# Column turning and splitting moved into three products of a two-block network kernel

## What was changed

The columns of three products (the input and the output product of layer 0, the input product of layer 1) are turned and split inside the product stage, and the separate column stages are gone. Each engine takes the column groups in a fixed place between the weight halves: in the first product three groups come ahead of the first half chunk and one behind it, in the other two the half chunk comes first. TensorE turns all groups first and then waits, before the first use of a group, until its low part is written. The first two weight chunks of layer 0 are loaded behind the inputs in the modulation stage, those of layer 1 in the stage that combines the expert results, once gather 24 of 32 has landed. The clearing and first loads of two modulation parts move from blocks of their own into the product stages. The zero fill stays in the first input product.

```diff
+class Columns:
+    def __init__(self, n_groups, first_k, source, cols, affine=None, scratch=None, before_weights=0):
...
 def split_product_stage(nc, name, psum, stream, n_tiles, operands, drain, shape, on_pool=None, on_sync=None, next_load=None,
+                        columns=None, ident=None, first_sync=None):
+        def column_groups(p):
+            if columns is None or p >= 2:
+                return range(0), range(0)
+            n, middle = columns.n_groups, half_k - columns.first_k
+            if p == 0:
+                return range(0, columns.before_weights), range(columns.before_weights, middle)
+            return range(middle, n), range(0)
...
         def _(sp):
+            if first_sync is not None:
+                first_sync(sp)
...
         def _(pe):
+            if columns is not None:
+                for j in range(columns.n_groups):
+                    for i in range(TOK // P):
+                        last = nc.tensor.transpose(psum[:, j, i * P:(i + 1) * P], columns.source(j, i), ident[:])
+                    last.then_inc(turned, 1)
+            split_to = 0
...
                     for k in range(half_k):
+                        if columns is not None and c == 0:
+                            group = min(max(half_k * p + k - columns.first_k, t), columns.n_groups - 1)
+                            if group >= split_to:
+                                pe.wait_ge(col_los, group + 1)
+                                split_to = group + 1
...
         def _(dve):
+            def column_lo(j):
+                k = columns.first_k + j
+                dve.wait_ge(col_his, j + 1)
+                full = psum[:, j, :]
+                if columns.affine is not None:
...
+                        ins = nc.vector.tensor_scalar(columns.scratch[:, j % 2, at], psum[:, j, at], scale, shift, ALU.mult, ALU.add)
...
+                nc.vector.tensor_tensor(columns.cols[1][:, k, :], full, columns.cols[0][:, k, :].bitcast(F32), ALU.subtract).then_inc(col_los, 1)
             for p in range(pieces + 2):
+                before, after = column_groups(p)
+                for j in before:
+                    column_lo(j)
                 if p < pieces:
                     dve.wait_ge(his, p + 1)
                     nc.vector.tensor_tensor(lo[:, p % 2, :, :], raw(p), hi[:, p % 2, :, :].bitcast(F32), ALU.subtract).then_inc(los, 1)
+                for j in after:
+                    column_lo(j)
...
 def first_modulation_stage(...):
             sp.dma_start(x[:, 2:4, :], i["ctx"].rearrange("(t p) d -> p t d", p=P)).then_inc(placed, 16)
+            for c in range(stream.depth):
+                stream.load(sp, c)
...
 def combine_norm_stage(...):
             vectors.loads(sp, gates_first=True)
+            sp.wait_ge(gathered[(total - 8) % depth], 16 * ((total - 8) // depth + 1))
+            for c in range(next_stream.depth):
+                next_stream.load(sp, c)
...
-            modulated_cols(nc, "h0", psum, ident, x, cols, mod_cols, 0, 1)
...
-                    part.start()
-                    split_rows_product(nc, "ab_in", psum, cols, stream, 4, proj, clear_zeros, fill_idle, ...)
+                    columns = modulated(x, cols, mod_cols, 0, 1, vectors.buf[:, 0, :].rearrange("p (a n) -> p a n", a=2), 3)
+                    split_rows_product(nc, "ab_in", psum, ident, cols, stream, 4, proj, columns, clears, fill_idle, ...,
+                                       part.first_loads)
...
-                split_transpose_stage(nc, "ab_o", psum, ident, 6, 4, ...)
-            part.start()
-            split_rows_product(nc, "ab_out", psum, cols, out_stream, 4, acc)
+            split_rows_product(nc, "ab_out", psum, ident, cols, out_stream, 4, acc, Columns(6, 2, ..., cols),
+                               on_pool=part.clear, first_sync=part.first_loads)
...
-            stream.start()
-                    modulated_cols(nc, "h1", psum, ident, x, cols, mod_cols, 1, 1)
-                    na_projections(nc, psum, cols, stream, q, k, v, bias)
+                        columns = modulated(x, cols, mod_cols, 1, 1, vectors.buf[:, 0, :].rearrange("p (a n) -> p a n", a=2), 0)
+                        na_projections(nc, psum, ident, cols, stream, q, k, v, bias, columns)
```

More of the change, by code:

```diff
@@ L232, in rows_product, with modulated, affine, split_product_stage @@
         drain, lambda c, t: (P, BANK))
-def split_product_stage(nc, name, psum, stream, n_tiles, operands, drain, shape, on_pool=None, on_sync=None, next_load=None):
+class Columns:
+    def __init__(self, n_groups, first_k, source, cols, affine=None, scratch=None, before_weights=0):
+        self.n_groups, self.first_k, self.source, self.cols = n_groups, first_k, source, cols
+        self.affine, self.scratch, self.before_weights = affine, scratch, before_weights
+def modulated(x, cols, mod_cols, layer, scale_kind, scratch, before_weights):
+    def affine(j, row):
+        return (mod_cols[:, layer, scale_kind * KD + j, row:row + 1], mod_cols[:, layer, (scale_kind - 1) * KD + j, row:row + 1])
+    return Columns(KD, 0, lambda j, i: x[:, i, j * P:(j + 1) * P], cols, affine, scratch, before_weights)
+def split_product_stage(nc, name, psum, stream, n_tiles, operands, drain, shape, on_pool=None, on_sync=None, next_load=None,
+                        columns=None, ident=None, first_sync=None):
     half_k = KD // 2
@@ L247, in split_product_stage @@
         products, v_drained, s_drained = st.sem("products"), st.sem("v_drained"), st.sem("s_drained")
+        turned, col_his, col_los, col_chain = (st.sem(k) for k in ("turned", "col_his", "col_los", "col_chain"))
         first_of = [sum(n_tiles(b) for b in range(c)) for c in range(n_chunks + 1)]
         pieces = 2 * n_chunks
+        assert columns is None or n_tiles(0) == half_k
         block = st.block()
@@ L313, in drains, with ranges, column_hi @@
                         drain(engine, c, t, psum[0:m, g % NBANKS, 0:n]).then_inc(drained, 1)
+        def ranges():
+            return [(row, slice(row * LAT, (row + 1) * LAT)) for row in range(TOK // LAT)]
         @block.scalar
         def _(act):
+            def column_hi(j):
+                to = columns.cols[0][:, columns.first_k + j, :]
+                act.wait_ge(turned, j + 1)
+                if columns.affine is None:
+                    ins = nc.scalar.activation(to, psum[:, j, :], ACT.Copy)
+                else:
+                    for row, at in ranges():
+                        scale, shift = columns.affine(j, row)
+                        ins = nc.scalar.activation(to[:, at], psum[:, j, at], ACT.Identity, scale=scale, bias=shift)
+                ins.then_inc(col_his, 1)
             for p in range(pieces + 2):
+                before, after = column_groups(p)
+                for j in before:
+                    column_hi(j)
                 if p < pieces:
@@ L327, in _ @@
         def _(dve):
+            chain = Chain(dve, col_chain)
+            def column_lo(j):
[3 more added lines that the diff above has]
+                if columns.affine is not None:
+                    if j >= 2:
+                        dve.wait_ge(col_los, j - 1)
+                    for row, at in ranges():
+                        scale, shift = columns.affine(j, row)
+                        ins = nc.vector.tensor_scalar(columns.scratch[:, j % 2, at], psum[:, j, at], scale, shift, ALU.mult, ALU.add)
+                    chain.then(ins)
+                    full = columns.scratch[:, j % 2, :]
+                nc.vector.tensor_tensor(columns.cols[1][:, k, :], full, columns.cols[0][:, k, :].bitcast(F32), ALU.subtract).then_inc(col_los, 1)
             for p in range(pieces + 2):
+                before, after = column_groups(p)
+                for j in before:
+                    column_lo(j)
                 if p < pieces:
@@ L369, in _ @@
             nc.vector.tensor_tensor(lo(j), full, hi(j).bitcast(F32), ALU.subtract).then_inc(los, 1)
[L372 to L387, removed]
 def transpose_stage(nc, name, psum, ident, n_groups, pieces, source, drain, loads=None):
@@ L527, in dve, with first_modulation_stage @@
             nc.vector.tensor_scalar(at, at, 1.0, None, ALU.add).then_inc(self.shifted, 1)
-def first_modulation_stage(nc, part, i, x, ident, cs):
+def first_modulation_stage(nc, part, i, x, ident, cs, stream):
     with Stage(nc, "mod") as st:
@@ L669, in _ @@
                 beside.dve(dve)
[L674 to L680, removed]
 def attention_stage(nc, name, psum, ident, units, score_parts, n_keys, bias, scale, values, out, dh, loads=None, on_pool=None):
@@ L2792, in _, with combine_norm_stage @@
             nc.gpsimd.tensor_tensor(x[:, 0, :], x[:, 0, :], vec[:, 1, :], ALU.add).then_inc(shifted, 1)
-def combine_norm_stage(nc, name, psum, ident, x, acc, routing, results, vectors):
+def combine_norm_stage(nc, name, psum, ident, x, acc, routing, results, vectors, next_stream):
     depth, n, vec, by_pe = 16, routing.tok_tiles, vectors.buf, 5
```

(100 more changed lines are left out.)

## What the kernel has to compute

```python
for l in range(DEPTH):
    mod = jax.nn.silu(c) @ w_mod[l] + b_mod[l]
    mod_c = jax.nn.silu(c_ctx) @ w_mod[l] + b_mod[l]
    sh1, sc1, g1, sh2, sc2, g2 = jnp.split(mod[:, None, :], 6, axis=-1)
    csh1, csc1, cg1, csh2, csc2, cg2 = jnp.split(mod_c, 6, axis=-1)
    h = x * (1.0 + sc1) + sh1
    hc = ctx * (1.0 + csc1) + csh1
    if l % 2 == 0:
        y, yc = mixer_ab(h, hc, ab_w_in[j], ...)      # h @ w_in, attention and Fourier mixing, @ w_out
    else:
        y, yc = mixer_na(h, hc, na_w_in[j], ...)      # h @ w_in, neighbourhood attention, @ w_out
    x = layer_norm(DN_ALPHA * x + g1 * y, ln1_g[l], ln1_b[l])
    ...                                               # routed experts on x, then a second norm
```

## Where the time went without the edit

| what | value |
|---|---|
| median of 3 runs | 3084.74 us (3083.55 to 3085.44) |
| span of the profiled execution | 3086.3 us |
| TensorE matmul busy | 2703.2 us, 88% of the span |
| VectorE busy | 1210.0 us, 39% |
| ScalarE busy | 857.9 us, 28% |
| mean granted TensorE clock | 0.935 of full speed |
| HBM traffic | 253 GB/s over the span |

### One profiled run, no edit

One profiled execution on the slowest core, in us unless ns is written; L12 is line 12 of the kernel. 1 busy time (PEld: TensorE's weight loads), 2 busy tenths in 40 slices (PEclk: granted clock), 3 DMA queues, 4 the chain that ended last, 5 costly groups with the idle time before them and its releaser, 6 DMA issues. The chain is left out here.

```text
span 3086.3 us, 45075 instructions
## 1 busy us (share of the span) xinstructions
PE 2703.2 (88%) x18056; PEld 1903.2 (62%) x18056; DVE 1210.0 (39%) x1954; ACT 857.9 (28%) x1256; POOL 185.0 (6%) x152
## 2 busy tenths in 40 slices
PE   4877599999997499799988959989889989898798
PEld 4766443344343287454544439977559989797698
DVE  2443532211111735322222145459545364445443
ACT  1142011111112223111111134336433354334442
POOL 0000310121001410000000000000100000000000
PEclk8998699999998799899999979999999999899899
DMA  8824699999997643389999965333344445251541
GB/s 329 337 92 165 280 383 426 404 380 379 426 393 294 248 137 157 139 334 424 410 425 425 424 250 209 150 115 137 123 162 193 167 177 199 96 187 36 222 179 75
DMA packets 111756, 778.74 MB, mean 252 GB/s; under 512 B 28088, under 2 KB 29688, under 8 KB 59224
## 3 DMA queue, kind: packets, MB, share of 16 engines
q1 hardware_dynamic: 90472, 717.79, 57.9%
q0 software_dynamic: 12432, 35.75, 3.0%
q10 hardware_dynamic: 8672, 22.71, 1.9%
HBM read 739.41 MB, written 42.61 MB: 253 GB/s over the span
## 5 line engine op out<-in xcount | busy, mean ns | idle before, releaser
L3182 PE MATMUL psum<-second_x_hi,ffn_up_hi 128*128 128x256 f32 x1408 | 401.9, 285 | 22.1 <-DVE ffn_up_lo L3291 22.1
L3182 PE MATMUL psum<-second_x_lo,ffn_up_hi 128*128 128x256 f32 x1408 | 401.3, 285 | 0.0
L3182 PE MATMUL psum<-second_x_hi,ffn_up_lo 128*128 128x256 f32 x1408 | 401.2, 285 | 0.0
L3182 PEld LDWEIGHTS psum<-second_x_hi,ffn_up_hi 128*128 128x128 f32 x1408 | 273.4, 194 | 25.0 <-DVE ffn_up_lo L3291 23.7
L3182 PEld LDWEIGHTS psum<-second_x_lo,ffn_up_hi 128*128 128x128 f32 x1408 | 273.3, 194 | 1.4
L3182 PEld LDWEIGHTS psum<-second_x_hi,ffn_up_lo 128*128 128x128 f32 x1408 | 273.1, 194 | 0.0
L1590 PE MATMUL psum<-experts_ahead_ring_up,moe_cols 128*64 128x512 f32 x1056 | 234.7, 597 | 0.0
L3259 DVE TENSOR_TENSOR ffn_up_lo<-second_ring_up,ffn_up_hi 128x4096 fp32r<-128x4096 f32 x40 | 177.0, 4425 | 110.0 <-ACT ffn_up_hi L3219 110.0
L1590 PEld LDWEIGHTS psum<-experts_ahead_ring_up,moe_cols 128*64 128x64 f32 x1056 | 73.1, 137 | 138.0 <-issue 137.2
L1954 DVE TENSOR_TENSOR experts_gated<-experts_silu,psum 128x256 f32<-128x256 f32 (+1 forms) x57 | 21.3, 374 | 326.6 <-ACT experts_silu L1740 326.6
L3219 ACT ACTIVATE ffn_up_hi<-second_ring_up 128x4096 fp32r<-128x4096 f32 x40 | 144.5, 3612 | 1.4 <-DMA second_ring_up<-in_ffn 1.4
(11 more groups left out here) (639 smaller groups left out, 5106.2 us busy)
## 6 DMA issues: line engine op xcount, KB each, us to landing
experts_ahead_ring_up<-in_experts SPq DMA_DIRECT2D x65, 2048.0 KB, 20.4
moe_ring_up<-in_experts SPq DMA_DIRECT2D x65, 2048.0 KB, 23.8
second_ring_up<-in_ffn SPq DMA_DIRECT2D x44, 2048.0 KB, 9.4
experts_ahead_ring_down<-in_experts SPq DMA_DIRECT2D x65, 1024.0 KB
moe_ring_down<-in_experts SPq DMA_DIRECT2D x65, 1024.0 KB
second_ring_down<-in_ffn SPq DMA_DIRECT2D x44, 1024.0 KB
second_ring_up<-in_attn_w_qkv SPq DMA_DIRECT2D x9, 2048.0 KB
results<-experts_y ACTq DMA_DIRECT2D x33, 512.0 KB
```

Source lines behind the costliest of these rows:

```text
L3182: last = nc.tensor.matmul(psum[:, 2 * m + kind, 0:LAT], w[:, j, k, at], h[:, k, :], start=k == 0 and which == 0, stop=k == KD - 1 and whic ...
```

## On the chip

Run time went down by 1.0%.

The kernel with the change took 3051.54 us in the median of four runs, against 3084.14 us for the kernel before (four runs). The ratio of the two is 0.9897 with a 95% interval of 0.9882 to 0.9912, so the change saves 31.8 us (27 to 36).

What follows compares the result with a forecast made beforehand. TensorE bounds most of the kernel but idles at the three changed places. Gains of 14.5 + 8.5 + 3 (net of 10.5 and a 7.5 charge) make 26, so 3084.7 - 26 = 3059 us, 8 in 10 between 3050 and 3068.

Steps and rivals of the forecast that it cites:

- First product: Input product of layer 0: starts after three column groups and half a weight chunk, by about 41 us; gain about 14.5 us.
- the zero fill behind the third weight chunk: First product: the fill still stands in the DMA queue behind the third chunk, but that chunk is issued earlier too.
- Output product: Layer 0, TensorE waits 10.3 us: half chunk beside transposes, four groups and second half under products; gain about 8.5 us.
- Neighbourhood product: Wait of 13.9 us: products begin one group after the first half chunk, then paced by VectorE; gain 10.5 us.
- Combine: 4 MB of early weights near 410 GB/s, 10 us, share DMA with the last seven gathers; 7.5 us charged.
- the step that the gathers end the combine: Combine: its end is set by the last seven gathers (3.7 MB), which share the DMA queue with the weights.
- The way to the other side: DMA queue swallows first gain, gathers lose 10 us, column waits cancel savings; near 3087 us; slower 0.01, within 0.2% 0.04.
- its three conditions: First gain swallowed by the DMA queue; gathers lose the full 10 us; column waits stretch products by as much as saved.

## Afterwards

### Why the prediction was right

The forecast was 3059 us, 26 less than before; measured were 3051.5, by the ratio 32 less, inside the stated range of 3050 to 3068 but near its lower edge. **The main cause is that TensorE no longer waits for columns it does not need yet: the first product of layer 0 started at 41.05 us instead of 55.84, after three column groups and not eight.** With all else of the change kept and the columns back in stages of their own, 3.4 of the 31.8 us were left; with the columns inside the product stage but all of them ahead of the first weight half, 12.3 us. So moving the columns into the stage gave about 9 us, and their order there about 19.

- *First product, forecast 14.5 us.* The step was: three groups at about 1.6 us and half a chunk end near 41 us, the rest runs under products. The first product started at 41.05 us instead of 55.84, 14.8 us sooner, and the stretch to its end shrank by 15.8 us; part of that last 1 us is the granted clock over the first 5 us of products, 0.66 instead of 0.53. That the zero fill behind the third weight chunk would not take this back held as well: the third chunk was issued at 51.4 us instead of 58.0.
- *Output product, forecast 8.5 us.* The step was: half a chunk is split beside the transposes, four groups and the second half under products. The stretch shrank by 10.6 us in the profiled run of the change, and by 9.0 in the traces of two variants with the same code there (one loads the neighbourhood weights later, one the first weights). TensorE's granted clock was 0.68 over the first 5 us of products before, 1.00 in the profile after and 0.66 in the two others. So about 9 us are the change's, close to the forecast; the other 1.6 came with the clock, and were luck.
- *Neighbourhood product, forecast 10.5 us.* Measured 9.1. The step was: of a wait of 13.9 us, products paced by VectorE's column groups leave about 3.4. The pacing cost just that, four waits of 3.4 us in all; the sum left out the 2.4 us that TensorE then waited for the second half chunk. The waits thus fell by 8.1 us, and the transposes began 1.0 us sooner behind the combine. The clock explains little: it was 0.70 over the first 10 us of products before, and after it was 0.83 over 10 us and 0.66 over 5 us behind the last wait, which is about 3.0 and 3.4 us lost against full speed.
- *Combine, forecast a loss of 7.5 us.* Measured 5.9, and with the weights loaded behind the last gather the combine came back from 74.8 to 69.3 us (68.9 before). The mechanism is shown; the step that the gathers end the combine was not quite right. Their last data came 9.9 us later, nearly the full 10 us of the weights' traffic, but before the change VectorE's sums ended 5.8 us behind those data and after it 1.9 us, so about 4 us of the delay did not reach the end of the combine. Traffic was little faster than the 410 GB/s reckoned with: 438 GB/s in the mean of the six 2 us slices in which both kinds of transfer ran (365 to 473).

The terms of the sum add up to 29.6 us in the trace where 26 was forecast. The trace as a whole gained 35.8; 5.5 of that is the experts stage, which took 642.4 us before and between 636.5 and 641.7 us in five traces with the changed code, a spread that the change does not explain. So the forecast of 26 was low by some 4 to 6 us and not by 10. The way to the other side, with the DMA queue eating the first gain and the products stretched, did not come about: of its three conditions only the gathers' loss of 10 us came true, and it cost the combine 5.9. Nor was its price right: by its own terms, no gain at any product and 10 us lost, it ends near 3095 us and not at 3087.

### What to carry to other kernels

When a producer stage and its consumer meet at a barrier, ask which piece the consumer needs first: here the order of the same instructions gave about 19 of 32 us. Dropping barriers and loading earlier gave about 9 us at the products by themselves, but 5.7 of these were lost where the early loads held up the gathers. An early load is worth something only once what hid its latency is gone: here 2.7 us at the first product. It is to be put where it doesn't share the DMA engines with transfers that the current stage ends on; waiting for the last gather instead of the twenty-fifth cost the next stage nothing and gave back 5.6 us. When you price a wait that is to go, look for the next wait that shows up behind it, such as the 2.4 us for the second half chunk.

### What the runs showed of the hardware

Transfers of two queues share the DMA engines: 4 MB of weights, issued while the last gathers were outstanding, delayed the last gather's data by 9.9 us, about the 10 us that this much traffic takes by itself at 410 GB/s, and the combine's end by 5.9 us. The Trainium skill, "DMA: Bandwidth & Descriptors", section "Queues, rings and completion order", says that each DMA engine takes turns between the queues that have work; the trace agrees, with both kinds of transfer in the same slices and VectorE's wait of 7.94 us for a gather that before was there.

TensorE's clock moved the output product by 1.6 us between kernels with the same code there. The lines are stretches of about 5 us (busy of PE, PEld, DVE, ACT and POOL, granted clock, DMA share, GB/s): the turning of the columns and then the first products, first of the kernel after, then of the one that loads the neighbourhood weights behind the last gather.

```profile
215.30:220.27 4.97, 4.48 (x24) 4.28 (x25) 3.04 (x3) 4.73 (x7) 0.92 (x1) 0.66 0.83 277
...
220.27:225.27 5.00, 5.00 (x22) 4.14 (x23) 5.00 (x6) 2.01 (x2) 0.00 (x0) 1.00 1.02 433
```

```profile
216.60:221.59 4.99, 2.81 (x25) 2.63 (x25) 3.04 (x3) 4.99 (x8) 0.93 (x1) 1.00 0.85 296
...
221.59:226.59 5.00, 5.00 (x15) 3.99 (x16) 5.00 (x6) 1.64 (x1) 0.00 (x0) 0.66 1.01 429
```

Both kernels start their products 5.0 us after the turning begins, when VectorE has written the first group. In the first the lower of the two levels (1.2 and 2.4 GHz) was granted from 215.8 to 219.2 us, under the 24 transposes. They took 4.48 us, which cost nothing since TensorE would have waited anyway; the clock rose while TensorE ran transposes alone, and the products ran at the upper level from the start, 22 in 5 us. In the second the transposes took 2.81 us at the upper level and TensorE then waited 2.2 us. The lower level was granted from 221.9 to 225.3 us, under the first products, of which only 15 fitted into the first 5 us. Why the clock fell earlier in the one than in the other, the runs do not show.
